# K's high parts halved into one buffer, its twin and half of V lent to the weight stream

### What does this kernel compute?

```python
D_MODEL, SEQ, DEPTH, N_HEADS = 1024, 512, 2, 16
FFN_HIDDEN = 2816; SGU_WIDTH = 2048; SGU_CHUNK = 128; SGU_GROUPS = 16

def forgetting_attention(h, w_in, b_f, w_out):
    proj = h @ w_in
    q, k, v, f_logit = jnp.split(proj, [D_MODEL, 2 * D_MODEL, 3 * D_MODEL], axis=-1)
    ...
    c = jnp.cumsum(log_f, axis=1).transpose(0, 2, 1)          # log_f = log_sigmoid(f_logit + b_f)
    ...
    s = q @ k * scale + cb[..., :, None] - c[:, :, None, :]   # per head and block of 128 queries, causal
    p = jax.nn.softmax(s, axis=-1)
    return concat(p @ v) @ w_out

def spatial_gating_mixer(h, w_in, ln_g, ln_b, w_s, b_s, w_out):
    z = jax.nn.gelu(h @ w_in, approximate=False)
    u, v = jnp.split(z, 2, axis=-1)
    mixed = (tril(w_s) per chunk and group) @ layer_norm(v) + b_s
    return (u * mixed) @ w_out

def swiglu_ffn(h, w_in, w_out):
    g, u = jnp.split(h @ w_in, 2, axis=-1)
    return (jax.nn.silu(g) * u) @ w_out

def reference(x, ...):
    x = x + forgetting_attention(rms_norm(x, ...), ...)
    x = x + swiglu_ffn(rms_norm(x, ...), ...)
    x = x + spatial_gating_mixer(rms_norm(x, ...), ...)
    x = x + swiglu_ffn(rms_norm(x, ...), ...)
    return rms_norm(x, final_norm_w)
```

### What does the change do?

The high parts of K's items are made per pair of heads (half an item each, at h = 0, 2, ... of the head loop) into `kh`, which lies where one of the four high slots was; the twin of that slot becomes the room `high1`, open once item 5 is used. The first half of V becomes the room `values0`, open once four pairs have been weighed. The room `hidden0`, which opened late, goes. Item 12 (first of ao) joins the plain ones: its first half is multiplied before the scores of the last head. `k_tmp` has one buffer instead of two; the features, the gate's rows and scratch, and the high parts after the attention are put at other addresses; the order of the loads after item 22 is 24 to 28, then 23.

```diff
-PLAIN = [FIRST["ao"] + 2, *range(WHOLE, N_ITEMS)]
+PLAIN = [FIRST["ao"], FIRST["ao"] + 2, *range(WHOLE, N_ITEMS)]
+HALVED = [*range(FIRST["k"], FIRST["ao"])]
...
-    if n < FIRST["ao"] + 2:
-        return n % 2
-    return 2 if n < FIRST["in0"] else (0, 1, 3, 2)[n % HI_SLOTS]
+    return {FIRST["ao"] + 1: 2, FIRST["ao"] + 3: 0}.get(n, (3, 1, 2, 0)[n % HI_SLOTS])
...
-HI_AFTER[FIRST["ao"] + 3] = HI_AFTER[FIRST["in0"] + 2] = FIRST["ao"] - 1
+for _n in (FIRST["ao"] + 1, FIRST["ao"] + 3, FIRST["in0"], FIRST["in0"] + 1):
+    HI_AFTER[_n] = FIRST["ao"] - 1
...
-ROOM = {"high2": (6, N_ITEMS), "high3": (FIRST["k"] - 1, N_ITEMS), "own": (FIRST["k"] - 1, N_ITEMS),
-        "queries": (9.5, N_ITEMS), "inputs0": (FIRST["ao"] - 1, 23), "inputs1": (FIRST["ao"] - 1, 31),
-        "hidden0": (FIRST["sv"] - 1, N_ITEMS)}
-
-LOADS = [*range(23), 24, 25, 26, 23, *range(27, N_ITEMS)]
+ROOM = {"high1": (5, N_ITEMS), "high2": (6, N_ITEMS), "high3": (FIRST["k"] - 1, N_ITEMS), "own": (FIRST["k"] - 1, N_ITEMS),
+        "queries": (9.5, N_ITEMS), "values0": (9.7, N_ITEMS), "inputs0": (FIRST["ao"] - 1, 23),
+        "inputs1": (FIRST["ao"] - 1, 31)}
+
+LOADS = [*range(23), *range(24, 29), 23, *range(29, N_ITEMS)]
...
+        kh = at("kh", [P, 2, KD, P], F32R, top[0] - 16 * ITEM)
...
-        k_tmp = place("k_tmp", [P, 2, T])
+        k_tmp = place("k_tmp", [P, T])
+        rms_row = place("rms_row", [P, T])
...
-        HI_AT = {1: 10, 5: 11, 9: 12, 14: 13}
-        LO_AT = {2: 10, 6: 11, 10: 12, 15: 13}
+        HI_AT = {14: 13}
+        LO_AT = {15: 13}
...
+                elif SLOT[n] == "high1":
+
+                    sp.wait_ge(items_used, 6)
...
-                elif SLOT[n] == "hidden0":
-
-                    sp.wait_ge(x1_done, 4)
+                elif SLOT[n] == "values0":
+
+                    sp.wait_ge(pv_done, PAIRS // 2)
...
+            def keys_weight_high(p):
+
+                n = FIRST["k"] + p // 2
+                if p < 2:
+                    act.wait_ge(items_used, FIRST["q"] + 1)
+                elif p % 2 == 0:
+                    act.wait_ge(k_done, p // 2)
+                else:
+                    act.wait_ge(items_used, n)
+                act.wait_ge(w_loaded[SLOT[n]], 16 * loads_before(n))
+                nc.scalar.activation(kh[:, p % 2, :, :], pair_columns(raw_of(n), p), ACT.Copy).then_inc(w_hi, 1)
...
-                r = slice(0, 4) if b == 0 else slice(6, 8)
-                nc.scalar.activation(oT[:, r, 0, :], oN[:, r, :], ACT.Copy).then_inc(oh_done, 1)
+                nc.scalar.activation(oT[b][:, :, 0, :], oN[:, 4 * b + 2:4 * b + 4, :], ACT.Copy).then_inc(oh_done, 1)
...
+                if h % 2 == 0 and h < H - 4:
+                    keys_weight_high(h // 2 + 2)
...
+            def keys_weight_low(p):
+
+                n = FIRST["k"] + p // 2
+                dve.wait_ge(w_hi, SPLIT_AT[n] + p % 2 + 1)
+                nc.vector.tensor_tensor(pair_columns(lo_of(n), p), pair_columns(raw_of(n), p),
+                                        kh[:, p % 2, :, :].bitcast(F32), ALU.subtract).then_inc(w_lo, 1)
...
-                    ready(n)
+                    pe.wait_ge(w_lo, lo_count(n, p % 2))
...
+                if h == H - 1:
+                    landed(FIRST["ao"])
+                    pe.wait_ge(k_scaled, PAIRS)
+                    pe.wait_ge(o_ready, 1)
+                    out_part(0, 0, True, False)
                 scores(h)
-                if h == H - 1:
-                    attention_out_part(0, 0)
-                elif h % 2 and h >= 3:
+                if h % 2 and 3 <= h < H - 1:
                     weigh((h - 3) // 2)
...
             weigh(PAIRS - 2)
-            attention_out_part(0, 1)
+            out_part(0, 1, False, False)
             turn(H - 1)
+            pe.wait_ge(ol_done, 1)
+            ready(FIRST["ao"] + 1)
+            out_part(1, 0, False, True)
             pe.wait_ge(s_shifted, H)
             spread_inverse(1)
-            attention_out_part(1, 0)
             weigh(PAIRS - 1)
-            attention_out_part(1, 1)
-            attention_out_plain()
+            out_part(1, 1, False, True)
```

More of the change, by code:

```diff
@@ L79 @@
     SPLIT_AT.append(_split)
-    _split += 0 if _n in PLAIN else PIECES if _n in PIECED else 1
+    _split += 0 if _n in PLAIN else PIECES if _n in PIECED else 2 if _n in HALVED else 1
 N_ATT, N_FF0, N_SGU, N_FF1, N_LAST = range(5)
@@ L106, in lo_count @@
 def lo_count(n, q):
[L108 to L111, removed]
+    return SPLIT_AT[n] + (piece_order(n).index(q) + 1 if n in PIECED else q + 1)
 def high_slot(n):
@@ L117, in high_slot @@
         return n % HI_SLOTS
-    if n < FIRST["ao"] + 2:
-        return n % 2
-    return 2 if n < FIRST["in0"] else (0, 1, 3, 2)[n % HI_SLOTS]
-HI_SLOT = {n: high_slot(n) for n in range(WHOLE) if n not in PLAIN}
+    return {FIRST["ao"] + 1: 2, FIRST["ao"] + 3: 0}.get(n, (3, 1, 2, 0)[n % HI_SLOTS])
+HI_SLOT = {n: high_slot(n) for n in range(WHOLE) if n not in PLAIN and n not in HALVED}
 HI_AFTER = {n: max([m for m in HI_SLOT if m < n and HI_SLOT[m] == HI_SLOT[n]], default=-1) for n in HI_SLOT}
-HI_AFTER[FIRST["ao"] + 3] = HI_AFTER[FIRST["in0"] + 2] = FIRST["ao"] - 1
-ROOM = {"high2": (6, N_ITEMS), "high3": (FIRST["k"] - 1, N_ITEMS), "own": (FIRST["k"] - 1, N_ITEMS),
-        "queries": (9.5, N_ITEMS), "inputs0": (FIRST["ao"] - 1, 23), "inputs1": (FIRST["ao"] - 1, 31),
-        "hidden0": (FIRST["sv"] - 1, N_ITEMS)}
-LOADS = [*range(23), 24, 25, 26, 23, *range(27, N_ITEMS)]
+for _n in (FIRST["ao"] + 1, FIRST["ao"] + 3, FIRST["in0"], FIRST["in0"] + 1):
[4 more added lines that the diff above has]
+LOADS = [*range(23), *range(24, 29), 23, *range(29, N_ITEMS)]
 def plan_loads():
@@ L202, in build_program @@
         wh = place("wh", [P, HI_SLOTS, ITEM], F32R)
-        room_at["high2"], room_at["high3"] = top[0] - 8 * ITEM, top[0] - 4 * ITEM
+        kh = at("kh", [P, 2, KD, P], F32R, top[0] - 16 * ITEM)
+        for i in range(1, HI_SLOTS):
+            room_at[f"high{i}"] = top[0] - 4 * (HI_SLOTS - i) * ITEM
         hQ = place("hQ", [P, KD, 2, P], F32R)
@@ L231, in build_program @@
         V = place("V", [P, 2, TT, BLK])
-        oT = at("oT", [P, PAIRS, 2, P], F32R, values_at)
+        room_at["values0"] = values_at
         x_in = at("x_in", [P, KD, T], F32, top[0] - 4 * TT * D)
@@ L245, in build_program @@
         fz = at("fz", [H, T], F32, work)
-        fa = at("fa", [H, T], F32, work + 4 * T)
         cT = at("cT", [H, T], F32, work + 8 * T)
@@ L251, in build_program @@
         k_hc = place("k_hc", [P, 2, T], F32R)
-        rms_row = place("rms_row", [P, T])
         mask = place("mask", [P, T])
+        fa = at("fa", [H, T], F32, top[0])
+        oT = [place("oT0", [P, 2, 2, P], F32R), at("oT1", [P, 2, 2, P], F32R, work + 24 * T)]
         smin = place("smin", [P, 2])
@@ L269, in build_program @@
         assert room_at["inputs1"] + 4 * ITEM <= top[0]
-        room_at["hidden0"] = room_at["inputs0"]
         v = at("v", [P, GW], F32, room_at["inputs1"])
-        assert base + 4 * KF * OWN <= room_at["hidden0"]
-        high = [wh[:, 0, :], wh[:, 1, :]]
-        high.append(place("high2", [P, ITEM], F32R)[:, :])
+        assert base + 4 * KF * OWN <= room_at["inputs0"]
+        sum_rows = at("sum_rows", [G + 1, G * OWN], F32, room_at["inputs0"])
+        y2 = at("y2", [P, D], F32, room_at["inputs0"])
+        wsT = at("wsT", [P, G, OWN], F32, room_at["inputs0"] + 4 * G * OWN)
+        high2 = place("high2", [P, ITEM], F32R)
         xT = place("xT", [P, KD, OWN])
         assert top[0] <= values_at
-        top[0] = values_at
+        top[0] = values_at + 4 * ITEM
+        y = at("y", [P, 2, BLK], F32, top[0])
+        offset = at("offset", [P, G, OWN], F32, top[0] + 8 * BLK)
         hT = place("hT", [P, KD, 2, P], F32R)
[L281 to L284, removed]
         room_at["queries"] = top[0]
         top[0] += 4 * ITEM
[L287 to L291, removed]
+        high1 = place("high1", [P, ITEM], F32R)
+        assert top[0] == work
         x1 = place("x1", [P, D])
-        high.append(at("high3", [P, ITEM], F32R, top[0])[:, :])
+        high3 = at("high3", [P, ITEM], F32R, top[0])
+        high = [wh[:, 0, :], high1[:, :], high2[:, :], high3[:, :]]
         mix = place("mix", [P, G, OWN])
@@ L297, in build_program @@
         wmask = place("wmask", [P, OWN])
+        sg = at("sg", [P, 2, HALFB], F32, top[0])
+        a_tok = at("a_tok", [P, 2, HALFB], F32, top[0] + 8 * HALFB)
+        squares = at("squares", [P, D], F32, top[0])
         sq2 = place("sq2", [P, KD, OWN])
@@ L375, in hi_of, with pair_columns @@
             return wh[:, slot, :] if n < FIRST["ao"] else high[slot]
+        def pair_columns(item, p):
+            return item.rearrange("p (k c) -> p k c", c=HALFB)[:, :, p % 2 * P:(p % 2 + 1) * P]
         def piece(item, q):
@@ L609, in _ @@
             nc.scalar.activation(rms_row[:, :], bank[1][:, :], ACT.Copy).then_inc(rms_ready, 1)
-            hi(8)
+            keys_weight_high(0)
```

(48 more changed lines are left out.)

### What does the profiler show before the change?

How to read it: one execution, slowest core, us unless ns; L and a number is a source line. 1 busy time by engine, 2 the same in 40 slices (tenths; PEclk the granted TensorE clock), 3 DMA queues, 4 the chain that set the end, 5 groups by cost and what they waited for, 6 DMA issues and landing times.

```text
span 414.5 us, 4935 instructions; the slowest of 8 cores (411.9 to 414.5 us)
## 1 busy us (share of the span) xinstructions
PE 392.8 (95%) x1922; PEld 267.0 (64%) x1922; DVE 225.3 (54%) x270; ACT 217.9 (53%) x279; POOL 43.6 (11%) x42
## 2 busy tenths in 40 slices
PE   8989999999999899999999999989999899999684
PEld 8868878887877566788878887763543344443222
DVE  2895757773654568899988888794100300000004
ACT  5944437676564877977778677844120421122002
POOL 2531000312111100000000000164050000000000
PEclk9999999999999999999999999999999899999997
DMA  8999999973330999999999999999999999999960
GB/s 201 320 323 329 333 325 272 311 257 103 101 103 0 249 291 273 279 334 283 285 319 335 341 335 338 331 330 337 342 333 332 335 337 332 340 336 315 341 219 25
DMA packets 19801, 116.31 MB, mean 281 GB/s; under 512 B 2610, under 2 KB 3011, under 8 KB 6724
## 3 DMA queue, kind: packets, MB, share of 16 engines
q1 hardware_dynamic: 19040, 114.89, 86.5%
q10 hardware_dynamic: 740, 1.12, 0.9%
HBM read 115.75 MB, written 0.26 MB: 280 GB/s over the span
## 4 chain that ended last, share of the span: by engine, by line
PE 72%; DVE 10%; DMA 10%; ACT 4%; issue 2%; SPq 1%; ACTq 0%; DVEq 0%
PE bank L1196 14%; PE bank L1198 14%; PE bank L1197 14%; PE bank L1508 11%; DMA raw<-w_out 8%; PE bank L1519 5%; PE bank L1529 3%; DVE wl L845 3%; DMA x_in<-x_all 2%; PE bank L1337 2%; ACT wh L563 2%; PE bank L1328 1%; DVE xl L877 1%; DVE wl L833 1%; PE bank L1585 1%
## 5 line engine op out<-in xcount | busy, mean ns | idle before, releaser
L845 DVE TENSOR_TENSOR wl<-raw,wh 128x2048 fp32r<-128x2048 f32 x24 | 54.7, 2288 | 8.8 <-ACT wh L563 8.7
L563 ACT ACTIVATE wh<-raw 128x2048 fp32r<-128x2048 f32 x24 | 45.9, 1915 | 8.4 <-PE bank L1198 5.5
L1508 PE MATMUL bank<-raw,h_own 128*64 128x512 f32 x192 | 46.6, 618 | 1.2 <-DVE h_own L871 1.2
L845 DVE TENSOR_TENSOR wl<-raw,high 128x2048 fp32r<-128x2048 f32 x16 | 36.5, 2288 | 4.1 <-ACT high L563 4.1
L563 ACT ACTIVATE high<-raw 128x2048 fp32r<-128x2048 f32 x16 | 30.6, 1919 | 4.3 <-PE bank L1198 4.3
L1135 DVE TENSOR_TENSOR xT<-xT,bank 128x256 f32<-128x256 f32 x4 | 1.7, 422 | 54.4 <-PE bank L1585 54.4
L1196 PE MATMUL bank<-wl,hT 128*128 128x512 f32 x68 | 27.7, 407 | 1.2 <-DVE wl L845 0.9
L1149 DVE TENSOR_TENSOR aT<-bank,sg 128x128 f32<-128x128 f32 x11 | 3.2, 292 | 46.7 <-ACT sg L807 46.7
L1508 PEld LDWEIGHTS bank<-raw,h_own 128*64 128x64 f32 x192 | 12.6, 140 | 22.3 <-issue 20.1
L1196 PE MATMUL bank<-xl,wh 128*128 128x512 f32 x64 | 26.4, 413 | 0.0
L1198 PE MATMUL bank<-wh,hT 128*128 128x512 f32 x64 | 25.3, 396 | 0.0
(11 more groups left out here) (260 smaller groups left out, 824.9 us busy)
## 6 DMA issues: line engine op xcount, KB each, us to landing
raw<-w_in SPq DMA_DIRECT2D x30, 1024.0 KB, 19.0
raw<-w_out SPq DMA_DIRECT2D x15, 1024.0 KB, 8.9
raw<-w_su SPq DMA_DIRECT2D x7, 1024.0 KB, 12.9
raw_high<-w_in SPq DMA_DIRECT2D x6, 1024.0 KB, 10.7
raw<-w_q SPq DMA_DIRECT2D x4, 1024.0 KB, 23.5
raw<-w_k SPq DMA_DIRECT2D x4, 1024.0 KB, 27.8
raw<-w_ao SPq DMA_DIRECT2D x4, 1024.0 KB, 14.8
raw<-w_sv SPq DMA_DIRECT2D x4, 1024.0 KB, 10.3
```

Of the source, the lines that this page charges most:

```text
L563: nc.scalar.activation(hi_of(n), raw_of(n), ACT.Copy).then_inc(w_hi, 1)
L845: nc.vector.tensor_tensor(lo_of(n), raw_of(n), hi_of(n).bitcast(F32), ALU.subtract).then_inc(w_lo, 1)
L1508: ins = nc.tensor.matmul(bank[b][side(kk % 2), :], h_own[:, kk, :], piece(raw_of(n), k), start=kk < 2, stop=kk >= KD - 2)
```

### How long did it take before?

| what | value |
|---|---|
| median of 3 runs | 417.1 us (416.7 to 417.55) |
| the profiled execution: its own time | 416.48 us |
| its span on the slowest core (core 3) | 414.5 us |
| spans of the 8 cores | 411.9 to 414.5 us |
| TensorE busy | 392.8 us (95%) |
| VectorE / ScalarE / GpSimd busy | 225.3 / 217.9 / 43.6 us |
| DMA | 116.31 MB, mean 281 GB/s |
| mean granted TensorE clock, core 3 | 0.99 of full speed |

### What happened to the run time?

Run time went down by 1.0%.

The changed kernel takes 412.86 us (412.14 to 413.21, 4 runs) beside 417.04 us (416.7 to 417.55, 4 runs) for the kernel before: 0.9899 of it, with a 95% interval of 0.9881 to 0.9916, so 4.2 us less. Its profiled execution took 413.03 us; the slowest core is again core 3, with a span of 411.1 us in place of 414.5. The mean span of the eight cores went from 413.2 to 409.1 us.

A forecast was written before the change was run, and what follows sets the result against it. The prediction took the weight stream to bound the kernel from 137 us on; about 6.0 us of waits saved less 0.5 us on TensorE's path gave 5.5 us, so 417.1 - 5.5 = 411.6 us, range 409.5 to 415.5.

The forecast's parts named there:

- The weight stream bounds the kernel from about 137 us to the end, at 334 GB/s: From 137 us: DMA share 1.00 at 334 GB/s, 3.14 us per 1.05 MB item; TensorE runs out of landed items near the end.
- Two items issued ahead of the last K item's use end the stream 6.3 us earlier: Stream's hole before the last K item's use: 28 items issued instead of 26, saving 2 x 3.14 = 6.3 us.
- The cost on TensorE's own path, put at 0.5 us: Attention: plain item 12 and K's split together take 0.5 us off the 6.0 us gain.
- K's split in eight pieces: Attention, on ScalarE and VectorE: same work in eight pieces, with room at 100 to 110 us; cost put at 0.2 us.
- the plain item: Item 12, before the last head's scores: four float32 products instead of twelve passes, some 0.7 us more, partly in idle time.
- The sum: Whole kernel: 6.0 - 0.5 = 5.5 us gained, from 417.1 to 411.6 us.
- The six waits are all that the stream costs: Near the kernel's end: TensorE waits six times for w_out items, in all 6.05 us, the last ending at 398.56 us.
- The 6.3 us cover the waits, after which TensorE sets the end: Kernel's end: the stream ending 6.3 us earlier covers the 6.05 us of waits; then TensorE itself sets the end.
- The strongest way to the other side: Attention: late half items cost 1 us per head pair, last K item and refill 7 us later, 418.5 us; slower: chance 0.07.

### Why was the prediction right in its time and wrong in several of its steps?

The forecast was 411.6 us, faster, in a range of 409.5 to 415.5, and the time is 412.86 us. The main cause of the gain is that the weight stream has more places to land in, 17 in place of 15 (16 from about 255 us on), so that it runs further ahead of TensorE and TensorE waits less for the last weights: 1.5 in place of 6.1 us in the mean of the cores. With everything of the change but the places, nothing is gained (430.5 us beside 429.9).

- **The weight stream bounds the kernel from about 137 us to the end, at 334 GB/s: held only from about 220 us.** In the kernel before the weights landed at 265 and 272 GB/s in the two slices from 150 to 170 us and at 301 from 180 to 220 us (means of the eight cores); the 334 GB/s are those of core 3 at 300 to 340 us. With both new places opened late they landed at 330 and 339 GB/s in those two slices, so there it is the places that hold the loads back, not the bandwidth; what keeps the rate at 301 to 311 from 180 to 220 us, in the kernel before, the changed one and that one alike, is not shown. At the end the stream did bound it. The kernel before waited 6.05 us on core 3 for items of the last product; after the change that is 3.16 us, and 1.5 in place of 6.1 us in the mean of the cores. With everything of the change but the places the kernel took 430.5 us beside 429.9 for the one before, and its cores waited 3.9 us for those items. With 17 places and the clock low in the same stretch the cores waited 0 us and ended 6 us earlier, 420.8 us (V's place opened late) and 421.2 us (both new places opened late) against 427.1 us. That stretch of low clock, 0.81 from about 13 to 175 us, is in all of them. At full clock the evidence is thinner: without the places one execution took 416.7 us, and no execution of the kernel before had all cores at full clock on that chip. In the saturated stretch a core reads 334 GB/s. The Trainium skill (HBM Reference, Specifications (TRN2)) gives some 358 GB/s for each core when both of a pair stream; the trace stays a little under that.

- **Two items issued ahead of the last K item's use end the stream 6.3 us earlier: wrong in what makes it, and about right in size.** The step held that a place is worth an item because it opens before the last K item is used. With both places opened only after that, on a chip where no core waits for the last weights, the kernel was as fast (0.9946 of the one before, against 0.9936 for the changed kernel). Its bytes say the same of the stream: at 140 us it was 1.9 MB behind the changed kernel, by 180 us it had landed 44.2 MB as against 44.3, and the last weights landed at 395.2 us as against 395.1. For some 40 us behind the restart there is bandwidth to spare: the changed kernel read 277 and 245 GB/s at 150 to 170 us, the one with late places 330 and 339, and so it caught up. So the number of places by 180 us counts, and the moment they open, up to there, does not. With the places of before and the clock low, the stream was 2 MB, two items, behind from 220 us on, so two items is the right amount. The prediction counted the items issued before the last K item is used, and not the places; that both counts give two is luck.

- **The cost on TensorE's own path, put at 0.5 us: mis-sized, it is 2.0 us.** I had 0.2 us for K's split in eight pieces and 0.3 us for the plain item, and took ScalarE's idle time at 100 to 110 us as proof that the halves come in time. The plain item's part was right: from the last K item's use, which restarts the loads, to the first product of the feed-forward it was 25.2 us before and 25.4 after. The split's 0.2 us is the term that was wrong: ahead of that use the change cost 1.8 us in the mean of the cores, 2.0 on core 3. The place that matters was the start of the head loop: there the third pair's half waits in ScalarE's order behind the first exponential, which waits for the first head's scores, and TensorE idles 1.55 us, from 83.8 us on core 3, on every core. The last K item's use, and with it the restart of the loads, moved from 134.1 to 136.1 us on core 3. With that one half split ahead of the loop, on the chip where no core waits for weights, the wait was gone, the mean restart went from 135.4 to 133.65 us and the landing of the last weights from 395.1 to 393.2, and the kernel went from 0.9936 to 0.9882 of the one before. What it would bring on the chip of the result was not run.

- **The sum.** Two items less the later restart, 6.3 - 2.0 = 4.3 us, is near what the stream's end moved by (the last issue on core 3 went from 393.82 to 389.67 us, the landing of the last weights from 402.6 to 398.6 in the mean of the cores), and near the 4.2 us that the time moved by. The forecast of 5.5 us was too large by about the mis-sized term.

- **The six waits are all that the stream costs: too small.** From the start of the last feed-forward (TensorE's product of the squares for its norm) to the end, the mean core took 86.5 us before and 80.5 after, 6.0 us less, though the idle times counted as waits fell by only 4.6. On the chip where no core waits that stretch takes 77.8 us. By that the stream cost some 8.7 us there before, not 6, and still costs some 2.8 (estimates, since the 77.8 us are another chip's). TensorE comes to that stretch 1.9 us later than before, and 6.0 - 1.9 = 4.1 us is what the mean span lost.

- **The 6.3 us cover the waits, after which TensorE sets the end: failed on this chip.** On the chip of the result six of eight cores still wait, 0.9 to 3.8 us, core 3 among them 3.16 us. On another chip, where the kernel before took 4.1 us less and so had less to gain, no core waits, and the gain of the whole change is 2.6 us (0.9936).

- **The strongest way to the other side**, each pair of heads 1 us late and 418.5 us, came about for one pair only, with 1.55 us, less than a quarter of the 7 us it was priced at. The mechanism was the right one to fear.

Made plain by itself in the kernel before, the first item of the attention's output showed no gain (430.46 against 430.7 us, with the clock low for a stretch in both), and its cores still waited 4.0 us for the last weights.

### What carries over to other kernels?

Where a stream of weights sets the end, count the places it can land in, for each stretch, and compare GB/s with the saturated stretch; here a DMA share of 0.99 went with 270 GB/s on a core that later read 334, so a share near 1.00 didn't show that the stream was full. A place that was opened late, but before the refill was over, was worth as much here as one opened early, so take the one that costs the compute engines least. Idle times alone understate what a late stream costs: 6.0 us came back where 4.6 us of them went. When work is cut in pieces and moved into a loop, look at the first turn of the loop, not at the mean load: here ScalarE's first piece stood behind an exponential that waited for the first scores, which the piece has no need of, and it cost 1.55 us.

### What was not expected of the hardware?

- The same kernel took 417.04 us on one chip and 412.95 us on another, both at full clock. By 340 us the changed kernel had landed 95.9 MB on the first and 96.7 MB on the second, so the second reads faster (333 against 328 GB/s for the weights between 220 and 340 us), and with it the change brought 2.6 us in place of 4.2.
- On two chips groups of cores were granted 0.81 of the clock for a stretch of about 160 us (on core 1, with both new places opened late: 0.81 from 14 to 175 us and 1.00 behind it). The kernel before took about 18 us more in executions with such a stretch than at full clock on the same chip (430.7 against 412.95 us). Where the clock fell within one execution differed from core to core: in that execution cores 0 to 3 had it in the attention and ended at 420.1 to 421.8 us, cores 4 to 7 from about 157 to 319 us, behind the attention, and ended at 423.9 to 424.2 us. What sets it off no run here shows.
- In the kernel before, core 3 had 3.4 us at half clock (1.2 GHz) from 324 us (0.91 in the slice from 320 to 340 us), and it cost nothing that can be seen: the cores with such a dip waited 4.0 to 6.1 us for the last weights, those without it 6.2 to 7.5. In the changed kernel on the chip where no core waits, the two cores with that dip ended at 406.9 and 407.6 us, the other six at 404.7 to 406.9.
